# Two-block transformer, float32: order of the splits and the output in the delta-rule mixer, the second load and the last norm

### What does this kernel compute?

```python
D, SEQ, D_FF = 1024, 256, 2816          # first block: 2 layers, mixer A (gated delta rule), then mixer B (windowed attention)
for layer in range(2):
    x = x + 0.5 * swiglu(rmsnorm(x, ffn1_norm[layer]), ffn1_w_gu[layer], ffn1_w_down[layer])
    x = x + (mixer_A if layer == 0 else mixer_B)(rmsnorm(x, mix_norm[layer]))
    x = x + 0.5 * swiglu(rmsnorm(x, ffn2_norm[layer]), ffn2_w_gu[layer], ffn2_w_down[layer])
x = rmsnorm(x, final_norm)
# second block: 16 meta tokens ahead, one layer (retention and latent attention), then a swiglu
h = concat(meta, x)
h = h + mixer_2(rmsnorm(h, norm_mix)); h = h + swiglu(rmsnorm(h, norm_ffn), w_gate, w_up, w_down)
return rmsnorm(h, norm_final)[:, 16:]

# mixer A, 8 heads of 128, chunks of C = 64
q, k, v = split(silu(causal_conv4(h @ w_in))); q, k = l2norm(q), l2norm(k)
decay = exp(g_i - g_j) for i >= j        # g: cumulative log decay of a head
L = strict_lower(beta * k @ k.T * decay)
u, w = solve(I + L, [v * beta, k * beta * exp(g)])
v_new = u - w @ S;  o = (q * exp(g)) @ S + (q @ k.T * decay) @ v_new;  S = S * exp(g_C) + k_dec.T @ v_new
y = (rmsnorm(o, out_norm) * silu(z)) @ w_out
```

### What was edited?

Weight slots of mixer A's output (the 19th and 20th slot of the stage) are split by both engines behind the inversion; the second product of a head group (`a_AT`) follows the first step of the inverse, and that of the last group goes into the inversion loop. Transposes of the heads use another order of PSUM banks and wait for an earlier reader. The output's first heads go through all their steps ahead of the second heads. The first stage's second slot is loaded in two transfers. F4's last pair of blocks is updated one block at a time, the last norm's weights are applied by ScalarE ahead of the root, and its last pair is scaled by GpSimd. The diff, cut to its core; left out are new semaphores and renamed or merged ones.

```diff
...
             dst = raw[:, s, 0:nk * wide].rearrange("p (k n) -> p k n", k=nk)
+            if g == 1 and not per:
+                sp.dma_start(dst[:, 0:nk // 2], src[:, 0:nk // 2]).then_inc(l_half, 16)
+                src, dst = src[:, nk // 2:nk], dst[:, nk // 2:nk]
             sp.dma_start(dst, src).then_inc(w_landed[s], 16)
...
                 c += m
+                if block_done is not None and b == 0:
+                    ins.then_inc(block_done, 1)
             ins.then_inc(w_used, 1)
...
             xs = x[:, 2 * c:2 * c + 2, tok]
+            if st == "F4" and c == 3:
+                n = (2 * UNITS + 4) * ffn_no[st] + 2 * UNITS + c
+                for b in range(2):
+                    xb = x[:, 2 * c + b, tok]
+                    if b == 0:
+                        dve.wait_ge(s_first, 4)
+                    else:
+                        dve.wait_ge(w_used, g + n_pair)
+                    nc.vector.scalar_tensor_tensor(xb, ps[:, b0 + b, SEQ:], scale, xb, ALU.mult, ALU.add).then_inc(s_add, 1)
+                    dve.wait_ge(s_add, n + b + 1)
+                    nc.vector.scalar_tensor_tensor(xb, ps[:, b0 + b, 0:SEQ], scale, xb, ALU.mult, ALU.add).then_inc((s_xh, s_x)[b], 1)
+                return
             if st[0] == "F":
...
+        def end_squares(act, c):
...
+            w0 = VEC_ROWS[NORM_OF["end"]]
+            if c == 3:
+                act.wait_ge(s_xh, 1)
+                nc.scalar.activation(sq[:, 6, QT], x[:, 6, QT], ACT.Square)
+                act.wait_ge(s_x, 4 * norm_no["end"] + 4)
+                nc.scalar.activation(sq[:, 7, QT], x[:, 7, QT], ACT.Square).then_inc(s_sq, 1)
+                return
+            squares(act, "end", c)
+            for k in (2 * c, 2 * c + 1):
+                ins = nc.scalar.activation(y[:, k, QT], x[:, k, QT], ACT.Copy, scale=vec[:, w0 + k:w0 + k + 1])
+            ins.then_inc(s_yw, 1)
...
                 ahead.to(out_g0(st, n_pair) + n_pair * (c + 1) + 2)
-                if nxt == "N":
+                if nxt == "end":
+                    end_squares(act, c)
+                elif nxt == "N":
                     both_squares(act, c)
...
                 scaled_high(act, stages[0], c)
-            act.wait_ge(w_landed[1], 32)
             for c in range(2):
                 h = slice(c * HALF, (c + 1) * HALF)
+                if c == 0:
+                    act.wait_ge(l_half, 16)
+                else:
+                    act.wait_ge(w_landed[1], 32)
                 nc.scalar.activation(whi[:, 1, h], raw[:, 1, h], ACT.Copy).then_inc(w_hi, 1)
...
             dve.wait_ge(s_rstd, norm_no["end"] + 1)
-            for c in range(4):
-                scaled_x(dve, "end", y, c).then_inc(s_y, 1)
+            for c in range(3):
+                dve.wait_ge(s_yw, c + 1)
+                yc = y[:, 2 * c:2 * c + 2, QT]
+                nc.vector.tensor_tensor(yc, yc, over_pair(rstd[:, QT], [P, 2, SEQ]), ALU.mult).then_inc(s_y, 1)
...
+        def last_pool(pool):
+            w0, yc = VEC_ROWS[NORM_OF["end"]], y[:, 6:8, QT]
+            w = vec[:, w0 + 6:w0 + 8].unsqueeze(2).broadcast_to([P, 2, SEQ])
+            pool.wait_ge(s_xh, 1)
+            pool.wait_ge(s_x, 4 * norm_no["end"] + 4)
+            nc.gpsimd.tensor_tensor(yc, x[:, 6:8, QT], w, ALU.mult).then_inc(s_yp, 1)
+            pool.wait_ge(s_yp, 1)
+            pool.wait_ge(s_rstd, norm_no["end"] + 1)
+            nc.gpsimd.tensor_tensor(yc, yc, over_pair(rstd[:, QT], [P, 2, SEQ]), ALU.mult).then_inc(s_yp, 1)
...
             for c in range(4):
-                sp.wait_ge(s_y, c + 1)
+                if c < 3:
+                    sp.wait_ge(s_y, c + 1)
+                else:
+                    sp.wait_ge(s_yp, 2)
                 sp.dma_start(out[:, 2 * c:2 * c + 2, :], y[:, 2 * c:2 * c + 2, META:]).then_inc(s_out, 16)
...
-            return (3, 4, 6)[p % 3] if p <= 8 else 3 + p % 2
+            return (3, 4, 6)[p % 3] if p <= 8 else 3 + (p + 1) % 2
...
                 if p >= 4:
-                    pe.wait_ge(sa["te"], p - 3 if p <= 8 else p - 2)
+                    pe.wait_ge(sa["te"], p - 3 if p <= 10 else p - 2)
                 for t in range(2):
...
                 for w in range(2):
+                    if g == 0 and w == 0:
+                        pe.wait_ge(sa["te"], 8)
                     if g >= 1:
...
                         if r >= steps - AG:
-                            ins = nc.tensor.matmul(ps[0:64, 4 - r % 2, o], a_P[64:P, n], a_YF[64:P, n, 64:P], start=True, stop=True)
+                            ins = nc.tensor.matmul(ps[0:64, 3 + r % 2, o], a_P[64:P, n], a_YF[64:P, n, 64:P], start=True, stop=True)
                         else:
                             for rows in HALVES:
-                                ins = nc.tensor.matmul(ps[rows, 4 - r % 2, o], a_P[rows, n], a_Y[rows, n], start=True, stop=True)
+                                ins = nc.tensor.matmul(ps[rows, 3 + r % 2, o], a_P[rows, n], a_Y[rows, n], start=True, stop=True)
                     ins.then_inc(sa["y"], 1)
...
             pe.wait_ge(sa["ol"], 2)
-            out_part(0, [0], range(0, half))
+            out_part(0, [0, 1], range(0, half))
             out_turn(0, 1)
-            out_part(0, [1], range(0, half))
             out_turn(1, 1)
...
                 if m == 16:
-                    ahead.to(g0 + 20)
                     inverse_turned(0)
...
                     finish(12)
-                ahead.to(g0 + m + 4)
+                ahead.to(g0 + min(m + 4, 19))
                 if 2 <= m <= 12:
...
+            ahead.to(g0 + 20)
             nc.scalar.activation(eps_t[:, 9:10], eps_t[:, 2:3], ACT.Sqrt)
...
             high_out(0, 0)
+            high_out(1, 0)
             out_squares(0, 1)
+            out_squares(1, 1)
             out_root(0, 1)
-            high_out(1, 0)
-            out_squares(1, 1)
             out_root(1, 1)
...
             g0, tok = first_slot["A"], tok_of["A"]
-            ahead.to(g0 + 2)
+            ahead.to(g0 + 3)
             nc.vector.memset(a_pre[:, :, :, 0:3], 0.0)
...
                 dve.wait_ge(sa["gr"], g + 1)
+                if g >= 2:
+                    dve.wait_ge(sa["kqu"], 2 * g - 2)
                 nc.vector.tensor_tensor(a_dec[:, g % 2], four(5), bc4(a_tab["a_mask"][:, :]), ALU.add).then_inc(sa["dm"], 1)
-            def decayed(g):
+            def decayed(g, w):
                 dve.wait_ge(sa["dec"], g + 1)
-                if g == 0:
+                if g == 0 and w == 0:
                     dve.wait_ge(sa["tt"], 9)
-                for w, dst in enumerate((a_LT, a_AT)):
-                    if w == 0:
-                        dve.wait_ge(sa["tt"], 9 + g)
-                    dve.wait_ge(sa["kq"], 2 * g + w + 1)
-                    nc.vector.tensor_tensor(dst[:, 4 * g:4 * g + 4], four(6 + w), a_dec[:, g % 2], ALU.mult).then_inc(sa["kqu"], 1)
+                if w == 0:
+                    dve.wait_ge(sa["tt"], 9 + g)
+                dve.wait_ge(sa["kq"], 2 * g + w + 1)
+                dst = (a_LT, a_AT)[w]
+                nc.vector.tensor_tensor(dst[:, 4 * g:4 * g + 4], four(6 + w), a_dec[:, g % 2], ALU.mult).then_inc(sa["kqu"], 1)
...
                 if m >= 1:
-                    ahead.to(g0 + m + 4)
+                    ahead.to(g0 + min(m + 4, 18))
                 if m == 3:
...
                 if m >= 13:
-                    decayed(m - 13)
+                    decayed(m - 13, 0)
                     first_inverse(m - 13)
+                    if m < 16:
+                        decayed(m - 13, 1)
             steps = (len(L_LEVELS) + 1) * AG
...
                     dve.wait_ge(sa["y"], r + 1)
-                    bank = 4 - r % 2
+                    bank = 3 + r % 2
                     if r >= steps - AG:
...
                     ins.then_inc(sa["yu"], 1)
+                if q == 1:
+                    decayed(3, 1)
                 if q == 6:
...
             for q in range(2):
+                ahead.to(g0 + 19 + q)
                 dve.wait_ge(sa["scan"], SCAN.index(("S", q)) + 1)
...
             out_gated(0, 0)
+            out_gated(1, 0)
+            low_out(0, 0)
+            low_out(1, 0)
             out_factor(0, 1)
-            low_out(0, 0)
-            out_gated(1, 0)
+            out_factor(1, 1)
             out_scaled(0, 1)
-            low_out(1, 0)
-            out_factor(1, 1)
+            out_scaled(1, 1)
             out_gated(0, 1)
-            out_scaled(1, 1)
             out_gated(1, 1)
```

More of the change, by code:

```diff
@@ L267, in build @@
         MORE = PARTS
+        l_half = sem("l_half")
         HALF = KB // 2 * WIDE
@@ L322, in slot_blocks @@
         def slot_blocks(pe, g, outs, rhs, widths=None, i=None, per=0, k_first=0, first=True, last=True, tok=None,
-                        ready=None):
+                        ready=None, block_done=None):
             name, k0, nk, c0, wide = slots[g]
@@ L517, in over_pair @@
             return ap.unsqueeze(1).broadcast_to(shape)
+        s_first = sem("s_first")
```

(37 more changed lines are left out.)

### What did one profiled run look like?

One profiled execution on the slowest core, in us unless ns is written; L12 is line 12 of the kernel. 1 busy time (PEld: TensorE's weight loads), 2 busy tenths in 40 slices (PEclk: granted clock), 3 DMA queues, 4 the chain that ended last, 5 costly groups with the idle time before them and its releaser, 6 DMA issues.

```text
span 1554.1 us, 26030 instructions
## 1 busy us (share of the span) xinstructions
PE 1495.3 (96%) x10398; PEld 1340.5 (86%) x10398; DVE 1098.4 (71%) x1316; ACT 768.9 (49%) x998; POOL 100.4 (6%) x95
## 2 busy tenths in 40 slices
PE   8999999998999999999987999999999889899997
PEld 6888899988888888888886988889989877888886
DVE  6887678765787767786577688757667656588854
ACT  6554459733554455544366554454344543364532
POOL 2000200110000010000100000012022000000000
PEclk9999999999999999999999999999999989999998
DMA  8564675410465456645733365457543413456451
GB/s 283 188 201 149 191 211 164 136 57 2 152 199 193 156 184 203 211 153 163 238 128 109 110 216 177 161 181 226 161 135 107 137 55 122 136 190 203 141 189 61
DMA packets 243965, 247.84 MB, mean 159 GB/s; under 512 B 4992, under 2 KB 241552, under 8 KB 243888
## 3 DMA queue, kind: packets, MB, share of 16 engines
q1 hardware_dynamic: 242112, 243.29, 49.0%
q0 software_dynamic: 1056, 2.30, 0.5%
q10 hardware_dynamic: 720, 1.17, 0.2%
HBM read 245.70 MB, written 1.05 MB: 159 GB/s over the span
## 4 chain that ended last, share of the span: by engine, by line
PE 80%; DVE 8%; ACT 7%; issue 3%; DMA 1%; POOL 0%; ACTq 0%; DVEq 0%; SPq 0%; POOLq 0%
PE ps L338 37%; PE ps L339 19%; ACT whi L302 4%; DVE wlo L308 3%; PE ps L1970 2%; PE ps L1971 2%; PE ps L1972 2%; PE ps L478 2%; PE ps L342 1%; PE ps L343 1%; PE ps L344 1%; PE ps L2131 1%; PE ps L1982 1%; PE ps L479 1%; PE ps L1191 1%
## 5 line engine op out<-in xcount | busy, mean ns | idle before, releaser
L308 DVE TENSOR_TENSOR wlo<-raw,whi 128x2048 fp32r<-128x2048 f32 (+3 forms) x259 | 533.7, 2091 | 106.7 <-ACT whi L302 106.6
L338 PE MATMUL ps<-u,whi 128*128 128x512 f32 x1600 | 560.4, 395 | 0.0
L302 ACT ACTIVATE whi<-raw 128x2048 fp32r<-128x2048 f32 (+3 forms) x259 | 436.7, 1723 | 51.7 <-PE ps L339 44.7
L339 PE MATMUL ps<-u,wlo 128*128 128x256 f32 x1600 | 450.8, 282 | 0.0
L338 PEld LDWEIGHTS ps<-u,whi 128*128 128x128 f32 x1600 | 300.6, 188 | 69.1
L338 PE MATMUL ps<-h,whi 128*128 128x512 f32 x880 | 308.1, 394 | 0.0
L339 PEld LDWEIGHTS ps<-u,wlo 128*128 128x128 f32 x1600 | 302.4, 189 | 0.0
L339 PE MATMUL ps<-h,wlo 128*128 128x256 f32 x880 | 247.5, 281 | 0.0
L338 PEld LDWEIGHTS ps<-h,whi 128*128 128x128 f32 x880 | 165.4, 188 | 38.1
L339 PEld LDWEIGHTS ps<-h,wlo 128*128 128x128 f32 x880 | 166.1, 189 | 0.0
L562 ACT ACTIVATE gate_a<-gate_s 128x512 f32<-128x512 f32 x55 | 34.8, 632 | 219.4 <-DVE gate_s L575 219.4
(11 more groups left out here) (392 smaller groups left out, 2382.6 us busy)
## 6 DMA issues: line engine op xcount, KB each, us to landing
raw<-in_ffn_w_gu SPq DMA_DIRECT2D x87, 1024.0 KB, 5.6
raw<-in_ffn_w_down SPq DMA_DIRECT2D x32, 768.0 KB, 5.5
raw<-in_w_in SPq DMA_DIRECT2D x22, 1024.0 KB, 5.3
raw<-in_ffn_w_down SPq DMA_DIRECT2D x32, 640.0 KB, 4.5
raw<-in_a_w_in SPq DMA_DIRECT2D x16, 1024.0 KB, 5.9
raw<-in_w_ffn_gate SPq DMA_DIRECT2D x11, 1024.0 KB, 5.4
raw<-in_w_ffn_up SPq DMA_DIRECT2D x11, 1024.0 KB, 6.3
raw<-in_b_w_in SPq DMA_DIRECT2D x6, 1024.0 KB, 7.4
```

The source lines that it names most:

```text
L302: nc.scalar.activation(whi[:, s, 0:n], raw[:, s, 0:n], ACT.Copy).then_inc(w_hi, 1)
L308: nc.vector.tensor_tensor(wlo[:, s, 0:n], raw[:, s, 0:n], whi[:, s, 0:n].bitcast(F32), ALU.subtract).then_inc(w_lo, 1)
L338: nc.tensor.matmul(o, whi[:, s, w], both, start=(first and k == 0), stop=False)
L339: ins = nc.tensor.matmul(o[:, 0], wlo[:, s, w], both[:, 0], start=False, stop=(last and k == nk - 1))
```

### What were the times without the change?

| | |
|---|---|
| time, median of three runs (lowest to highest) | 1558.41 us (1555.65 to 1558.6) |
| time of the profiled execution | 1555.87 us |
| its span | 1554.1 us |
| PE busy | 1495.3 us (96%) |
| DVE busy | 1098.4 us (71%) |
| ACT busy | 768.9 us (49%) |
| POOL busy | 100.4 us (6%) |
| mean granted clock of TensorE | 0.986 |
| PE busy in mixer A, 197 to 387 us | 34.81 of 36.0, 51.28 of 54.0, 13.00 of 13.0, 8.50 of 8.5, 8.50 of 8.5, 2.64 of 6.0, 33.42 of 34.0, 12.73 of 13.0, 3.13 of 6.5, 10.20 of 10.5 us |

### What did the forecast say?

The prediction took TensorE to set the pace in the mixer, with other engines' work counting only where it waits. Its terms, 3.0 + 2.0 + 2.8 + 1.5 + 0.8 + 1.5 + 0.4 = 12.0 us, took 1558.4 to 1546.4, range 1541.5 to 1552.5.

### Faster or slower?

Change in run time: -0.72%.

The changed kernel takes 1546.23 us (four executions, 1545.47 to 1548.81), the kernel before 1557.78 (four, 1555.65 to 1558.6): 11.55 us less, a ratio of 0.9928 with the interval 0.9914 to 0.9942. The two profiled executions, 1555.87 and 1546.89 us, lie closer: 9.0 us between their spans.

A forecast was written before the change was run, and what follows sets the result against it.

The forecast's parts named there:

- The pause before the inversion: Mixer, before the inversion: TensorE's 3.4 us wait for VectorE's first masked product shrinks as later work moves behind; 3.0 us back.
- The clock behind it: Inversion: without the pause, most of the time lost at half clock (groups 0.85 against 0.47 us) returns, 2.0 us.
- The output's first heads ahead: Mixer's output: first heads' low halves before second heads' sums let the output projection start about 2.8 us earlier.
- The opening: Mixer's opening: earlier splits may give 0.4 us.
- TensorE sets the pace in the mixer: Mixer: TensorE is almost always busy, so work taken off VectorE or ScalarE counts only where TensorE waits.
- The banks: Mixer's transposes: the bank change frees perhaps 1.5 of 2.3 us that TensorE waits for a bank ScalarE still reads.
- The second slot in two loads: Kernel's start: the second slot's halves save most of a 1.11 us wait, 0.8 us.
- The end: Kernel's end: shorter scaling and a last update covering one block give about 1.5 us together.
- The scaling: Kernel's end: the 3.25 us scaling becomes three shorter products beside one on GpSimd, part of about 1.5 us.
- The feared loss: Mixer's scan: late splits stand before its copies, delaying scan and output about 2 us each, about 1562 us; slower 0.03.

### Why the forecast of 1546.4 us held, and where its terms failed

The main cause: VectorE did work for later in front of what TensorE needed next, and the change takes it out of the way at three places of mixer A. Between the two traces that is 4.2 us for the splits and the second product put behind the inversion, 3.0 us for the output's first heads, and 1.9 us for a split at the mixer's opening that now falls into a wait for the tables. The splits, the output's order and the earlier split at the opening were each shown alone: with only the splits put off the kernel before took 1554.02 us against 1557.63 (ratio 0.998, interval 0.9971 to 0.999); with only the output's new order its stretch from the scan to the update of x fell from 29.4 to 26.5 us; with only the earlier split at the opening the 88.4 us from F0's update to the first masked decay rows became 86.6. What the moved second product adds was not separated: from the transposes of the inverse to the scan it took 43.1 us before, 39.8 with only the splits put off and 38.9 in the changed kernel.

- **The pause before the inversion** was forecast to give 3.0 us. It gave 2.25: the pause fell from 3.4 to 1.1 us. Of what is left about 1.0 us is a second step of VectorE's first inverse, which took 1.40 us beside a product of GpSimd where the step before it took 0.42.
- **The clock behind it** (half clock behind the long pause, gone without it) was forecast to give 2.0 us, and the stretch behind gave 1.97. There are eight traces, of the two kernels and six variants. All three with a pause of 3.4 or 3.5 us there show the granted clock at 0.50 of full behind it, all five with 1.1 or 1.4 us show 1.00. That the size fits so well is luck: in the three traces with the long pause the stretch up to the scan took 34.6, 35.1 and 36.1 us, against 33.1 in the changed kernel.
- **The output's first heads ahead** were forecast to give 2.8 us. The traces of before and after show 2.96 (2.52 up to the projection and 0.44 in it). In other executions it is more: of four traces with the old order three had half clock behind the 3.0 us pause, of four with the new order, whose pause is 0.5 us, none. Put back in the changed kernel, the old order took 1551.13 us against 1546.23. The forecast left this out, since the one trace that it read was the one without the fall.
- **The opening** was forecast to give 0.4 us and gave 1.93. Here the step failed that TensorE sets the pace in the mixer and work off VectorE counts only where TensorE waits. TensorE did wait little at the opening, 1.2 us; but it then ran only as far ahead as the chain of VectorE and ScalarE let it, and that chain kept the whole gain.
- **The banks** (transposes that wait for an earlier reader) were forecast to give 1.5 us and gave nothing: from F0's update of x to the transposes of the inverse it took 115.32 us with the old ones put back in the changed kernel, 115.30 with the new. The 1.9 us of waits for the bank went, and the wait for VectorE's masked decay rows grew from 1.2 to 2.6 us. It is the same failed step: a wait named after ScalarE's bank was really a lead over the slower engines.
- **The second slot in two loads** was forecast to give 0.8 us and gave 0.6 between the two traces; it was not run alone.
- **The end** was forecast to give 1.5 us and gave 0.1. The stretch with the update by blocks, from the sums to the scaling, got 0.75 shorter as meant, though that was not run alone. The scaling was the step that failed: from its start to the end it took 6.8 us and not 6.1. Beside GpSimd's product one of VectorE's took 1.75 us in place of 0.69. GpSimd's pair was ready at 1540.1 us, but its store stands last in the queue and was issued at 1541.7, behind the store of VectorE's third pair; from there to the end it was 3.4 us, in the kernel before 2.9. With the last pair scaled by VectorE the 6.80 us were 5.84. The Trainium skill, in "SBUF — State Buffer", section "SBUF: two separate sides", says that a VectorE operation with two inputs in SBUF and a GpSimd operation that reads SBUF exclude each other for a whole instruction. The trace agrees: of the three products the one that began beside GpSimd's ended at about 1540.7 us, 0.55 us after GpSimd's end at 1540.1, and with all four on VectorE each took 0.68 to 0.69 us.

That the sum, 12.0 us, met the 11.55 of the medians is in good part luck, as errors cancel: banks, end and pause were 3.7 us too high, the opening 1.5 too low. By the pair of traces the sum was 3 us too high. The medians lie further apart than the traces chiefly because the kernel before was profiled in one of its shorter executions: 1555.87 us, where its 24 executions run from 1555.57 to 1559.69 with a median of 1557.4. The fall of the clock at the output, seen in three of four traces and missing in that one, costs up to 2.3 us behind that pause and is the likely reason; that it happened in the slower executions was not traced.

The feared loss, that the late splits stand in front of the scan's copies and delay it, did not come. VectorE ran them in waits that it had anyway: from the scan's first product to the second copy of its state it took 7.7 us both before and after.

### What carries over to other kernels?

Ask of a wait not only how long it is but which chain of engines is the slower one over the stretch: a wait taken away from the engine that runs ahead comes back at its next meeting point, and time taken off the slower chain counts even where the fast engine hardly waits. Work for later belongs behind the results that the critical engine stands for, and a pause can cost more than its length, as the clock may fall behind it: here it did behind all three pauses of 3.4 to 3.5 us and behind three of four of 3.0 us. Before a product is given to GpSimd, see whether VectorE has products with two SBUF inputs at that moment, and where its store stands in the queue.

### What did the runs show of the hardware?

- The clock's fall is not the same in each execution. The output's 3.0 us pause was followed by 0.50 in three traces and by 1.00 in one, with the same instructions. The changed kernel's 2.6 us wait for the masked rows was followed by 0.50 in its own trace and in that with the output's old order put back, but not in that with the last pair scaled by VectorE. The Trainium skill, in "TensorE: Matmul & The Clock Gate", section "What's actually happening", calls half clock the default that activity lifts, and says that the point of this change varies from run to run. The traces agree: behind the output's 3.0 us pause the clock stayed at 0.50 up to 378.4 us in one (products from 375.6) and up to 380.6 in another (products from 374.4).
- Short waits can be followed by half clock too. At the scan's start, behind waits of 0.2 and 0.5 us, two of the eight traces show 0.50 (with only the splits put off, and with only the earlier split at the opening) and six 1.00. In mixer B of the changed kernel it fell at 786.2 us, behind waits of 1.1 and 0.7 us; the kernel before had the same two waits there and kept 1.00. So the length of a wait alone does not tell.
- Mixer B, with the same instructions in all, took from 94.3 to 96.5 us between the norm sums ahead of it and the next, with half-clock stretches in different places. So one pair of traces can't carry a difference below 2 us without marks inside it. The four traces of the kernel before and its variants took 94.3 to 95.8 us, the four of the changed kernel and its variants 95.8 to 96.5; whether the change itself costs mixer B a microsecond stays open.
- GpSimd's step of a product of 128 x 512 took 1.04 us alone (the weights at the end) and 1.70 us beside VectorE's products, so both sides lose.
